# Pacing the last nine weight slabs: an issue that also waits for a landing two slabs back

### What is the reference?

```python
z = rmsnorm(x) @ W_in                     # 1024 x 7168: u, v, B, C, h, gate_A, gate_B
a = gelu(u) * spatial_gate(layernorm(gelu(v)))
bconv = B * causal_depthwise_conv3(C * h)
m = sigmoid(gate_A) * (a @ W_pA) + sigmoid(gate_B) * (bconv @ W_pB)
x = x + m @ W_o
x = x + (silu(xn @ W_gate) * (xn @ W_up)) @ W_down      # xn = rmsnorm(x)
y = rmsnorm(x)
```

### What was edited?

For slabs 64 to 72 SyncE waits, ahead of the wait for the slot, until every transfer of the slab two places earlier has landed. So from there at most two slabs are under way. The loads, their sizes, their order and everything on the other engines stay.

```diff
 RAW = 6
 RING = 4
+PACED = 9
 PITCH = SLAB + 2 * P
...
         def _(sp):
             for n in range(SLABS):
                 slot = n % RAW
+                if n >= SLABS - PACED:
+
+                    seen = n - 2
+                    for i in range(transfers(seen)):
+                        sp.wait_ge(raw_loaded[seen % RAW][i], 16 * loads_to(seen, i))
                 for i in range(2):
```

### What did one profiled run look like?

One profiled execution on the slowest core, in us unless ns is written; L12 is line 12 of the kernel. 1 busy time (PEld: TensorE's weight loads), 2 busy tenths in 40 slices (PEclk: granted clock), 3 DMA queues, 4 the chain that ended last, 5 costly groups with the idle time before them and its releaser, 6 DMA issues.

```text
span 248.6 us, 3043 instructions; the slowest of 8 cores (245.5 to 248.6 us)
## 1 busy us (share of the span) xinstructions
PE 219.0 (88%) x1058; PEld 143.5 (58%) x1058; DVE 209.8 (84%) x258; ACT 178.0 (72%) x228; POOL 13.9 (6%) x20
## 2 busy tenths in 40 slices
PE   0039999996999899999999988999999999999991
PEld 0037745553676466666665554566666669566990
DVE  0742989999899999989997999999898988869972
ACT  3660998795392698888674887976967775788852
POOL 0031409001010000000000000000000000000000
PEclk9999999998999999999999999999999999999999
DMA  5999999999999899999999999999999999999911
GB/s 141 265 355 306 351 337 341 339 347 322 322 324 349 285 290 310 331 349 339 341 341 352 348 332 347 336 347 339 340 328 316 341 347 347 340 343 324 339 44 47
DMA packets 12438, 77.95 MB, mean 314 GB/s; under 512 B 1708, under 2 KB 1708, under 8 KB 3720
## 3 DMA queue, kind: packets, MB, share of 16 engines
q1 hardware_dynamic: 11892, 77.22, 92.1%
q0 software_dynamic: 304, 0.36, 0.7%
q10 hardware_dynamic: 228, 0.18, 0.3%
HBM read 77.42 MB, written 0.34 MB: 313 GB/s over the span
## 4 chain that ended last, share of the span: by engine, by line
PE 48%; DVE 21%; DMA 21%; ACT 4%; issue 2%; SPq 2%; ACTq 0%
DMA w_raw<-in_slabs_dram 21%; DVE w_lo L733 15%; PE z L374 14%; PE z L369 13%; PE z L370 13%; ACT w_hi L578 2%; SPq L341 2%; PE acc L394 2%; PE acc L389 1%; PE acc L390 1%; PE z L390 1%; PE turn_ps L443 1%; PE z L394 1%; PE z L389 1%; DVE stats L764 1%
## 5 line engine op out<-in xcount | busy, mean ns | idle before, releaser
L733 DVE TENSOR_TENSOR w_lo<-w_raw,w_hi 128x1024 fp32r<-128x1024 f32 (+1 forms) x156 | 174.8, 1171 | 15.9 <-ACT w_hi L578 15.1
L578 ACT CAST w_hi<-w_raw 128x1024 fp32r<-128x1024 f32 (+1 forms) x156 | 145.7, 994 | 21.2 <-DMA w_raw<-in_slabs_dram 20.7
L369 PE MATMUL z<-w_hi,act_hi 128*72 128x512 f32 (+2 forms) x144 | 58.8, 408 | 0.8 <-ACT w_hi L578 0.4
L370 PE MATMUL z<-w_hi,act_lo 128*72 128x512 f32 (+2 forms) x144 | 58.0, 403 | 0.0
L374 PE MATMUL z<-w_lo,act_hi 128*72 128x512 f32 (+2 forms) x144 | 47.5, 407 | 4.7 <-DVE w_lo L733 4.5
L369 PE MATMUL z<-w_hi,a_hi 128*72 128x512 f32 (+1 forms) x112 | 42.0, 380 | 0.0
L370 PE MATMUL z<-w_hi,a_lo 128*72 128x512 f32 (+1 forms) x112 | 41.7, 377 | 0.0
L374 PE MATMUL z<-w_lo,a_hi 128*72 128x512 f32 (+1 forms) x112 | 32.7, 379 | 1.7 <-DVE w_lo L733 1.7
L374 PEld LDWEIGHTS z<-w_lo,act_hi 128*72 128x72 f32 (+2 forms) x144 | 21.4, 153 | 19.7 <-DVE w_lo L733 8.5
L369 PEld LDWEIGHTS z<-w_hi,act_hi 128*72 128x72 f32 (+2 forms) x144 | 22.1, 153 | 13.4 <-ACT w_hi L578 1.3
L370 PEld LDWEIGHTS z<-w_hi,act_lo 128*72 128x72 f32 (+2 forms) x144 | 22.0, 153 | 11.2 <-issue 0.4
(11 more groups left out here) (112 smaller groups left out, 142.2 us busy)
## 6 DMA issues: line engine op xcount, KB each, us to landing
w_raw<-in_slabs_dram SPq DMA_DIRECT2D x68, 1024.0 KB, 11.8
w_raw<-in_slabs_dram SPq DMA_DIRECT2D x8, 512.0 KB, 12.7
w_raw<-in_slabs_dram SPq DMA_DIRECT2D x4, 256.0 KB, 13.2
xt<-in_x_t_dram SPq DMA_DIRECT2D x2, 256.0 KB, 5.3
ws<-in_ws_t_dram POOLq DMA_DIRECT2D x1, 288.0 KB, 8.4
out_y_dram<-u SPq DMA_DIRECT2D x1, 144.0 KB
out_y_dram<-u ACTq DMA_DIRECT2D x1, 144.0 KB
col<-in_cols_dram ACTq DMA_DIRECT2D x1, 36.0 KB, 3.4
```

Of the source, the lines that this page charges most:

```text
L369: pe.matmul(out, hi[:, k], w_hi[:, n % RING, c], start=k == first_k, stop=False)
L370: pe.matmul(out, lo[:, k], w_hi[:, n % RING, c], start=False, stop=False)
L578: act.copy(w_hi[:, s % RING, at], w_raw[:, s % RAW, at]).then_inc(hi_ready, 1)
L733: dve.tensor_tensor(w_lo[:, s % RING, at], w_raw[:, s % RAW, at], fbits(w_hi[:, s % RING, at]), ALU.subtract).then_inc(lo_ready, 1)
```

### What were the times without the change?

| | before |
|---|---|
| time, median of 3 (lowest to highest) | 249.42 us (249.26 to 249.96) |
| the profiled execution's own time | 250.32 us |
| its span, slowest core (all cores) | 248.6 us (245.5 to 248.6) |
| TensorE busy | 219.0 us (88%) |
| VectorE busy | 209.8 us (84%) |
| ScalarE busy | 178.0 us (72%) |
| weight queue (q1) | 77.22 MB, 92.1% of 16 engines' span |
| rate over the span | 313 GB/s from DRAM |

### Faster or slower?

Change in run time: +0.75%.

| | before | after |
|---|---|---|
| time, median of 4 (lowest to highest) | 249.69 us (249.26 to 250.03) | 252.18 us (251.73 to 252.79) |
| ratio, 95% interval | | 1.0075 (1.0046 to 1.0104) |
| span, slowest core (all cores) | 248.6 us (245.5 to 248.6) | 250.2 us (246.4 to 250.2) |

What follows compares the result with a forecast made beforehand. The prediction took the weight stream, then TensorE, as the bound. A loss of 0 to 1.8 us over nine slabs, less about 0.5 to 1 us hidden, left about +0.3 us on 249.42: 249.7 us, range 248.3 to 251.6.

Steps and rivals of the forecast that it cites:

- What bounds the kernel there: Where the change acts: weight stream first, queue never empty up to about 220 us; matmuls alone from 225.5 to 243.1 us.
- About five in the queue: Weight queue before the change: a slab landing 15.24 us after issue, at about 3.0 us each, had about five queued.
- When slab n-2 lands, slab n-1 still has some 3.0 us to run: At each paced issue: about 2.4 us for issue, start and receipt, so the next slab has perhaps 0.6 us to spare.
- Engines apart by about 1 us: The 16 DMA engines towards the end: a share of 0.87 says some are done about 1 us before others.
- the early ones will idle, the last one hardly: DMA engines at paced slabs: those done about 1 us sooner run dry, the latest barely; 0 to 0.2 us lost per slab.
- About 2.4 us for issue, start and receipt of a transfer: Fixed cost of a small transfer, set against some 3.0 us of slab n-1 still to run at a paced issue.
- 0 to 0.2 us lost per slab, 0 to 1.8 us over nine: Slabs 64 to 72: estimated loss from DMA engines idling at the paced issues, before what TensorE's lag hides.
- TensorE's small lag hides about half a microsecond to one: End of the stream: TensorE runs a little behind the loads, so about 0.5 to 1 us of the loss stays hidden.
- The sum: Whole kernel: loss over nine slabs less what TensorE's lag hides, about +0.3 us on 249.42.
- The way to the other side: Slabs land complete about 1 us sooner, the matmul stretch from 225.5 us starts earlier: 248.4 us; faster by over 0.3%: 0.27.

### Why was the prediction right or wrong?

The prediction was 249.7 us, range 248.3 to 251.6, with "within 0.3%" as the likeliest outcome; the kernel became 0.75% slower (0.46 to 1.04%). The main cause: with the next slab issued only when the one two back has landed, the DMA engines run short of work around each paced issue, because a landing comes long after most engines have gone on to the next slab. When slab 62 landed, 0.82 of slab 63 had already been moved; so slab 64 was issued with 0.18 slab left in the queue and those behind it with 0.66 to 0.84, and a started slab delivers little for its first 2 us. On the slowest core the rate fell to 25 GB/s around 209 us and stayed near 293 afterwards, against 324 to 347 in the kernel before. What shows it is the amount left: with the issue waiting for the landing three slabs back (1.04 to 1.38 left) the kernel took 252.5 us against 253.3 for the kernel before on that chip, with no loss; with the landing one slab back (nothing left) it took 269.1 us, with slabs 4.95 us apart instead of 3.16.

- **What bounds the kernel there** (the weight stream until about 220 us, then TensorE): right. The stream that comes later carried the end with it, from 243.10 us for the last matmul to 244.63.
- **"About five in the queue"**, read from 15.24 us of latency over 3 us a slab: too many. Counted in bytes, 2.8 to 3.5 slabs were still to be moved ahead of a new one. The rest of the latency I put down to the slab itself and to its last engines.
- **"When slab n-2 lands, slab n-1 still has some 3.0 us to run"**, so that the next slab, at 2.4 us for issue and start, comes just in time: this is the step that failed. It took a landing for the moment when the engines turn to the next slab. A landing is the last engine's, and the others were most of a slab past it: 0.18 slab, some 0.6 us at 3.16 us a slab, was left at the first paced issue, and about 0.75 slab, 2.4 us, at the others. That is barely the 2 us of a start, and the engines are not level. The Trainium skill says in DMA: Bandwidth & Descriptors, section Why a DMA increments its semaphore by 16 and not by 1, that a transfer's engines finish independently and that only the full count means landed; the trace agrees, with the 0.82.
- **"Engines apart by about 1 us", "the early ones will idle, the last one hardly"**: mis-sized, from a DMA share of 0.87 near the end. In the deep queue the engines had on average moved 0.7 to 0.8 slab beyond a landing, more than 2 us of stream. At 208 us nearly all of them idled on the slowest core (share 0.14 and 0.06).
- **About 2.4 us for issue, start and receipt of a transfer**, taken from the wait for the output store: right in size. With the issue waiting for the slab just ahead, a slab took 4.9 us, 2 of them before the rate reached 400 GB/s. The Trainium skill, DMA: Bandwidth & Descriptors, section Anatomy of one DMA — SWDGE (gpsimd) path, gives for a transfer issued by GpSimd 2.0 us plus its bytes at 436 GB/s; that would be an estimate of 4.4 us for a slab. The Trainium skill puts most of the fixed part there behind the last byte; here, issued by SyncE, the landing came 0.3 us after the last packet, and the cost stood at the front.
- **"0 to 0.2 us lost per slab, 0 to 1.8 us over nine"**: too small, since it sums slabs with 0.6 us to spare. The last landing came 2.6 us later against the same slab (62.00 us from slab 53 to 72, 59.43 before). With one single hold, on slab 64, the kernel took 1.0092 of the time before; with eighteen slabs paced 1.0255. So the first hold has a hole of its own, and every further paced slab of a long stretch costs about 0.5 us by the times, 0.35 to 0.4 by the bytes in the traces.
- **"TensorE's small lag hides about half a microsecond to one"**: right in kind, a little small. The time from the last landing to the end shrank by 1.2 us (9.70 to 8.48). Engines that end closer together gave back about 1 us more, which the prediction did not count. With the same nine waits put nine slabs earlier the time from the last landing to the end shrank by only 0.6 us, and the kernel lost 1.7% instead of 0.75%.
- **The sum** (+0.3 us, likeliest no change; "slower by over 0.3%", which came, had a chance of 0.35): too small. Its own terms reach 1.8 - 0.5 = 1.3 us at most. The +1.9 us by the ratio is 251.3 us on the 249.42 of the forecast and falls within the range only by the slack at its upper end, so with luck; the median itself, 252.18 us, lies above 251.6.
- **The way to the other side** (engines that no longer run ahead, slabs that land complete sooner): the first half happened. The run-ahead fell to about 0.2 slab, and slab 64 landed 5.8 us after slab 62, 6.2 before, in spite of the hole. But that is a stock that can be spent once; the later landings were farther apart.

How the change's 1.9 us splits between the first hold and the other eight is seen only in one trace of each kernel, from different sets of runs. The single hold on slab 64 costs as much by the times (the intervals overlap). By the bytes the nine waits made the stream 4.5 us later than before between 62.5 and 72 slabs moved, the single hold 3.2; at the end 2.2 us of the one and 1.2 of the other came back, from engines that end closer together and from the shorter time behind the last landing. So the other eight do have a price, and the end gives about all of it back. A single hold on slab 69 gave 1.0046 (1.0013 to 1.0079), too wide to confirm it.

### What carries over to other kernels?

A landing semaphore is a late sign: in a deep queue the engines are already most of a transfer further on, so holding back an issue until a landing leaves less in flight than the count of transfers says. Before limiting a queue, measure a transfer alone (here 2 us before it runs at its rate) and keep clearly more than that queued at the worst moment: 0.75 slab, about 2.4 us of stream, still cost 0.35 us or more a slab, and 1.04 to 1.38 slabs (three under way) cost nothing in the measured time. A high DMA share does not prove a full stream: look at GB/s beside it.

### What did the runs show of the hardware that was not expected?

With slabs one at a time a core drew 400 to 410 GB/s once they were running, above the 347 of the steady stream, while the DMA share was the same (0.96 to 1.00). And with the change the share stood at 1.00 for ten microseconds at 293 GB/s. So at much the same share the rate differed by more than a third; why a lone slab runs faster isn't shown.
